# Gathering the u and v rows of the PEER experts by separate transfers into separate rings

### Which function is being tuned?

```python
def _peer(h, w_q, sub_keys, u_tab, v_tab):
    def chunk_fn(hc):                                   # 128 tokens
        ...
        cand_i = (i1[..., :, None] * N_KEYS + i2[..., None, :]).reshape(hc.shape[0], PEER_HEADS, PEER_TOPK * PEER_TOPK)
        top_s, pos = lax.top_k(cand_s, PEER_TOPK)
        idx = jnp.take_along_axis(cand_i, pos, axis=-1)
        g = jax.nn.softmax(top_s, axis=-1)
        u = jnp.take(u_tab, idx, axis=0)
        act = jax.nn.gelu(jnp.einsum('chkd,cd->chk', u, hc).astype(F32), approximate=False)
        w = (g * act).astype(hc.dtype)
        return jnp.einsum('chk,chkd->cd', w, jnp.take(v_tab, idx, axis=0))
```

### Which lines change?

The table `uv` is no longer made; the two tables are passed as they are. Each unit has two gathers of 128 rows of 4 KB instead of one of 128 rows of 8 KB. The v gather of a unit is issued four units behind its u gather. A u slot is free after VectorE's dot, a v slot after TensorE's product, both tested for every unit. The index tile has three buffers, since v still reads the older one. SBUF use of the rings is unchanged.

```diff
-        ring = s.sb("ring", [P, RING, ROW])
+        u_ring, v_ring = s.sb("u_ring", [P, RING, D]), s.sb("v_ring", [P, RING, D])
...
-        idx = [s.sb(f"idx{u}", [P, TOPK], U32) for u in range(2)]
+        idx = [s.sb(f"idx{n}", [P, TOPK], U32) for n in range(3)]
...
             def _(pool):
-                for g in range(N):
-                    u = g % 2
-                    pool.wait_ge(idx_done, g + 1)
-                    for k in range(TOPK):
-                        if k % BATCH == 0:
-
-                            pool.wait_ge(row_used, g * TOPK + k + BATCH)
-
-                            pool.sem_inc(slots_granted, 1)
-                        pool.indirect_dma_start(
-                            out=ring[:, k % RING, :], out_offset=None, in_=a["uv"],
-                            in_offset=bass.IndirectOffsetOnAxis(ap=idx[u][:, k:k + 1], axis=0)).then_inc(row_in[k % RING], 16)
+                def gather(table, to, n, landed):
+
+                    g, k = divmod(n, TOPK)
+                    pool.indirect_dma_start(
+                        out=to[:, n % RING, :], out_offset=None, in_=a[table],
+                        in_offset=bass.IndirectOffsetOnAxis(ap=idx[g % 3][:, k:k + 1], axis=0)).then_inc(landed[n % RING], 16)
+
+                for n in range(N * TOPK + LAG):
+                    if n < N * TOPK:
+                        if n % TOPK == 0:
+                            pool.wait_ge(idx_done, n // TOPK + 1)
+                        if n >= RING:
+
+                            pool.wait_ge(dot_done, n - RING + 3)
+                        gather("peer_u", u_ring, n, u_in)
+                    if n >= LAG:
+
+                        pool.wait_ge(row_used, n - LAG + 1)
+                        gather("peer_v", v_ring, n - LAG, v_in)
...
-                        dve.wait_ge(row_in[k % RING], g * (TOPK // RING * 16) + (k // RING + 1) * 16)
+                        dve.wait_ge(u_in[k % RING], g * (TOPK // RING * 16) + (k // RING + 1) * 16)
...
                             for k in range(j * BATCH, (j + 1) * BATCH):
+                                pe.wait_ge(v_in[k % RING], g * (TOPK // RING * 16) + (k // RING + 1) * 16)
                                 for h in range(2):
                                     last = nc.tensor.matmul(acc[:, h, :], diag[:, k % RING, :],
-                                                            ring[:, k % RING, D + h * HALF:D + (h + 1) * HALF],
+                                                            v_ring[:, k % RING, h * HALF:(h + 1) * HALF],
```

More of the change, by code:

```diff
@@ L61 @@
 EXPERTS = NK * NK
-ROW = 2 * D
 RING = 8
+LAG = 4
 BATCH = 2
@@ L1216, in peer @@
             s.sem(n) for n in ("gelu_done", "weight_done", "diag_done", "tile_ps", "var_done", "root_done", "x_out"))
-        held, slots_granted, iota_in = s.sem("held"), s.sem("slots_granted"), s.sem("iota_in")
-        row_in = [s.pool_dma_sem(f"row_in{k}") for k in range(RING)]
+        held, iota_in = s.sem("held"), s.sem("iota_in")
+        u_in, v_in = ([s.pool_dma_sem(f"{n}{k}") for k in range(RING)] for n in ("u_in", "v_in"))
         wq_in = [s.sem(f"wq_in{h}") for h in range(PH)]
@@ L1298, in route_pairs, with route_experts @@
                     nc.vector.tensor_scalar(neg_max[:, u:u + 1], top[2][:, 0:1], -1.0, None, ALU.mult).then_inc(max_done, 1)
-                def route_experts(u):
+                def route_experts(u, g):
                     grid = [P, TOPK, TOPK]
@@ L1309, in route_experts @@
                     steps.link(dve, nc.vector.tensor_scalar(key[0][:], key[0][:], float(NK), float(layer * EXPERTS), ALU.mult, ALU.add))
-                    nc.vector.tensor_tensor(idx[u][:], key[0][:], key[1][:], ALU.add).then_inc(idx_done, 1)
+                    nc.vector.tensor_tensor(idx[g % 3][:], key[0][:], key[1][:], ALU.add).then_inc(idx_done, 1)
                 def route_share(u, g):
@@ L1319, in dot_batch @@
                     for k in range(j * BATCH, (j + 1) * BATCH):
-                        dve.wait_ge(row_in[k % RING], g * (TOPK // RING * 16) + (k // RING + 1) * 16)
+                        dve.wait_ge(u_in[k % RING], g * (TOPK // RING * 16) + (k // RING + 1) * 16)
                         dve.wait_ge(dot_done, g * TOPK + (k + 1))
-                        nc.vector.scalar_tensor_tensor(product[k % 2], ring[:, k % RING, 0:D], 1.0, h2b[tu][:], ALU.mult, ALU.mult,
+                        nc.vector.scalar_tensor_tensor(product[k % 2], u_ring[:, k % RING, :], 1.0, h2b[tu][:], ALU.mult, ALU.mult,
                                                        accum_out=dots[u][:, k:k + 1]).then_inc(dot_done, 1)
@@ L1336, in _ @@
                     route_pairs(u, u)
-                    route_experts(u)
+                    route_experts(u, u)
                     route_share(u, u)
@@ L1357, in _ @@
                             elif j == NJ - 1 and more:
-                                route_experts(u)
+                                route_experts(u, g + 2)
                         if more:
@@ L1544, in layout @@
         i["lru_lambda"][0].reshape(2, NB, LB).transpose(2, 1, 0)], -1)
-    uv = np.concatenate([i["peer_u"], i["peer_v"]], -1).reshape(DEPTH * EXPERTS, ROW)
     wq = i["peer_w_q"].reshape(DEPTH, KC, P, PH, 2 * NK).transpose(0, 3, 2, 1, 4)
@@ L1558, in layout @@
         "gains": gains, "attn_w_out": i["attn_w_out"][0], "peer_wq": wq,
-        "sub_keys": i["peer_sub_keys"].transpose(0, 3, 1, 2), "uv": uv,
+        "sub_keys": i["peer_sub_keys"].transpose(0, 3, 1, 2), "peer_u": i["peer_u"].reshape(-1, D), "peer_v": i["peer_v"].reshape(-1, D),
         "rope": rope_tables(), "rot": rope_rotation(), "eye": np.eye(P, dtype=np.float32), "iota": np.arange(TOPK, dtype=np.float32)}.items()}
```

### What does the profiler show before the change?

One profiled execution on the slowest core, in us unless ns is written; L12 is line 12 of the kernel. 1 busy time (PEld: TensorE's weight loads), 2 busy tenths in 40 slices (PEclk: granted clock), 3 DMA queues, 4 the chain that ended last, 5 costly groups with the idle time before them and its releaser, 6 DMA issues. The chain is left out here.

```text
span 4538.5 us, 36568 instructions
## 1 busy us (share of the span) xinstructions
PE 3655.6 (81%) x9400; PEld 1721.9 (38%) x9400; DVE 3139.6 (69%) x7133; ACT 1307.0 (29%) x3048; POOL 1525.1 (34%) x1380
## 2 busy tenths in 40 slices
PE   8899678887887887887887777886887887887776
PEld 1355244343343333433432234444433433433232
DVE  6488556777777777777777764634777777777775
ACT  0298312222222222222222221321222222222221
POOL 0011013443443443444444440001444444444443
PEclk9899789998999998999999999998999999999999
DMA  9433248999999999999999992115999999999998
GB/s 410 157 100 140 91 190 357 414 410 375 416 402 366 403 394 373 395 404 372 397 408 375 413 415 93 63 52 224 385 406 407 373 400 415 368 406 397 384 412 342
DMA packets 227210, 1509.87 MB, mean 333 GB/s; under 512 B 24980, under 2 KB 37604, under 8 KB 56420
## 3 DMA queue, kind: packets, MB, share of 16 engines
q0 software_dynamic: 191616, 1368.48, 74.4%
q1 hardware_dynamic: 33288, 133.19, 7.6%
q10 hardware_dynamic: 2112, 6.03, 0.4%
HBM read 1481.03 MB, written 26.57 MB: 332 GB/s over the span
## 5 line engine op out<-in xcount | busy, mean ns | idle before, releaser
L1510 PE MATMUL peer_acc<-peer_ring,peer_diag 128*128 128x512 f32 x5120 | 2478.6, 633 | 663.6 <-ACT peer_diag L1387 663.2
L1269 POOL DMA_INDIRECT peer_ring<-in_uv,peer_idx x1280 | 1472.7, 1151 | 2014.7 <-PE peer_acc L1510 1604.1
L1323 DVE SCALAR_TENSOR_TENSOR peer_product<-peer_ring,peer_h2b 128x1024 f32<-128x1024 f32 x1280 | 1567.2, 1240 | 520.9 <-DMA peer_ring<-in_uv,peer_idx 507.0
L1510 PEld LDWEIGHTS peer_acc<-peer_ring,peer_diag 128*128 128x128 f32 x5120 | 996.0, 201 | 1978.8 <-issue 1050.9
L1380 ACT ACTIVATE peer_gelu<-peer_dots 128x2 f32<-128x2 f32 x640 | 130.4, 204 | 1919.7 <-DVE peer_product L1323 1919.1
L1387 ACT ACTIVATE peer_diag<-eye_sb,peer_weight 128x128 f32<-128x128 f32 x1280 | 443.8, 394 | 146.7 <-DVE peer_weight L1329 145.5
L1464 PE MATMUL peer_scorer<-peer_wq,peer_h2Tb 128*128 128x256 f32 x1280 | 308.0, 387 | 27.8 <-DMA peer_keys<-in_sub_keys 27.8
L1464 PEld LDWEIGHTS peer_scorer<-peer_wq,peer_h2Tb 128*128 128x128 f32 x1280 | 247.8, 195 | 120.3 <-issue 92.4
L1329 DVE TENSOR_TENSOR peer_weight<-peer_gelu,peer_share 128x2 f32<-128x2 f32 x640 | 103.4, 162 | 257.1 <-ACT peer_gelu L1380 257.1
L435 PE MATMUL lru_ps<-lru_hT,lru_wx 128*128 128x512 f32 (+1 forms) x640 | 214.1, 491 | 1.2 <-ACT lru_hT L325 1.2
L1096 PE MATMUL post_ps<-out_w,post_mt 128*128 128x512 f32 x368 | 163.9, 606 | 32.7 <-DMA post_mt<-mixed_scratch 32.7
(11 more groups left out here) (173 smaller groups left out, 2648.4 us busy)
## 6 DMA issues: line engine op xcount, KB each, us to landing
mod_w<-in_mod_w SPq DMA_DIRECT2D x24, 2048.0 KB, 15.9
peer_ring<-in_uv,peer_idx POOLq DMA_INDIRECT x1280, 10.3
peer_wq<-in_peer_wq SPq DMA_DIRECT2D x16, 1024.0 KB, 14.0
lru_wx<-in_w_in SPq DMA_DIRECT2D x10, 1024.0 KB, 5.0
projected_scratch<-lru_h POOLq DMA_DIRECT2D x20, 384.0 KB, 2.6
out_w<-in_lru_w_out SPq DMA_DIRECT2D x1, 5120.0 KB, 21.8
h_scratch<-post_h2b POOLq DMA_DIRECT2D x10, 512.0 KB, 2.9
h2T_scratch<-post_h2Tb POOLq DMA_DIRECT2D x10, 512.0 KB, 2.9
```

The source lines that it names most:

```text
L1269: pool.indirect_dma_start(out=ring[:, k % RING, :], out_offset=None, in_=a["uv"], in_offset=bass.IndirectOffsetOnAxis(ap=idx[u][:, k:k + 1 ...
L1323: nc.vector.scalar_tensor_tensor(product[k % 2], ring[:, k % RING, 0:D], 1.0, h2b[tu][:], ALU.mult, ALU.mult, accum_out=dots[u][:, k:k + 1 ...
L1510: last = nc.tensor.matmul(acc[:, h, :], diag[:, k % RING, :], ring[:, k % RING, D + h * HALF:D + (h + 1) * HALF], start=False, stop=False)
```

### How fast was the old version?

| | |
|---|---|
| time, median of 3 runs | 4545.38 us (4536.51 to 4557.13) |
| time of the profiled execution | 4540.16 us |
| its span | 4538.5 us |
| busy: PE, DVE, POOL, ACT | 81%, 69%, 34%, 29% |
| indirect gathers | 1280; POOL busy 1472.7 us with them, mean 1151 ns; median 10.3 us from issue to landing |
| queue of the gathers | 74.4% of 16 DMA engines' span, 1368.48 MB |
| HBM, mean of the span | 332 GB/s |

### Faster or slower?

New time over old: 1.0159, so slower.

The changed kernel takes 4616.63 us in the median of four runs (4610.43 to 4621.6), the kernel before 4541.51 us beside it: a ratio of 1.0159, 95% interval 1.013 to 1.0188, or 75 us more. The profiled execution took 4616.62 us, its span 4614.8 us.

The account below looks back on a forecast made before the run. The prediction took the DMA engines to bound the peer stages, with POOL's issuing close behind and overlapping. 4545 + 333 us, less some tens won back by the deeper look-ahead, gave 4865 us, 8 times in 10 between 4680 and 5050.

Parts of the forecast that it names:

- The DMA engines set the pace: Peer stages: the gather queue alone fills 96.2% of the 16 engines, 2.68 us a unit, while VectorE and POOL wait.
- 4 KB rows cost 2.84 us of DMA time a unit instead of 2.59, +333 us: Peer gathers: at the attention loads' 369 GB/s, 2.94 us a unit at the old share, +333 us over 1280 units.
- close to being a second limit: POOL's issuing in the peer stages: two gathers make 2.9 us a unit, alone +0.22 us a unit, +280 us.
- The two limits overlap, they don't add: Peer stages: the DMA cost of +333 us and POOL's issuing cost of +280 us are not summed.
- the DMA term: The +333 us in the sum, for 4 KB rows taking 0.26 us more a unit over 1280 units.
- The freer u ring and the lag: Peer rings: earlier release of u slots and the deeper look-ahead win back a few tens of us.
- The way to a faster kernel, 4455 us: Peer stages: 4 KB rows as good as 8 KB, two issues in 2.48 us, idle 3% closed; faster by over 0.5%: 9%.

### Why the prediction missed

The forecast was slower, at 4865 us (4680 to 5050); measured were 4616.6 us, 75 us more and not 320. The size was four times too large. The direction held, but through another mechanism than the one that carried the sum, so there was luck in it.

The main cause of the 75 us: each unit now needs two gathers issued by GpSimd, and that issuing sets the pace. Between 1300 and 2650 us GpSimd spent 1015.5 us in 983 gathers and 295 us in the 0.30 us gaps behind them, 97% of the stretch. Taking half of the bytes away while keeping the issues left the kernel no faster (4737.4 us), and the same bytes with one issue a unit took 4128.5 us. Keeping the changed kernel whole, but feeding VectorE's dot from PSUM so that it no longer holds GpSimd up, brought it to 4537.4 us, level with the kernel before (ratio 0.9994); whether the kernel before would gain from the same move was not tried. The Trainium skill, SBUF — State Buffer, section Who interferes with whom, states that a VectorE instruction with two SBUF inputs contends with a GpSimd instruction that reads SBUF; by that rule, the traces agree: 98 of 107 gathers that began inside such a dot were long in the kernel before, 111 of 165 in the changed one and 123 of 155 with half rows, and none of 275 and 301 once one input lay in PSUM. A gather reads its 128 indices from SBUF; that it is this read which waits was not tested by itself. The same section infers that a tensor-tensor instruction leaves descriptor generation, GpSimd's part in issuing a DMA, alone; for these gathers the measurement decides: the 21 that began inside a tensor-tensor step of 128x256 in the changed kernel all ended 0.80 to 0.82 us after its end.

Step by step:

- **"The DMA engines set the pace" before: fits the traces.** The gather queue filled 96.2% of the engines' time, and GpSimd waited 638.1 of 1350 us for slots. The kernel before with half of its bytes, one gather a unit still, took 4128.5 us against 4544.6: the bytes were its limit.
- **4 KB rows cost 2.84 us of DMA time a unit instead of 2.59, +333 us: wrong, and the step that failed.** (At a share of 96.2% the 2.84 us are 2.95 us a unit and not 2.94, which changes nothing.) I took 369 GB/s from a few attention loads of the kernel before, a short burst, and from its busy share, and carried it over to a full queue. In a full queue 4 KB rows ran at a flat 409 GB/s, 2.56 us a unit; 8 KB rows, from 2450 to 2650 us of the kernel before, ran at 415 GB/s, 2.53 us. So the smaller rows cost about 0.04 us of DMA time a unit and not 0.25. The share misled: 98.2% in the changed kernel, though its gathers landed in 6.3 us, against 12.9 us once the queue was really full. The Trainium skill, DMA: Bandwidth & Descriptors, section Why small descriptors are slow (HBM only), gives about 3 cycles per packet beside one per 32 bytes; an estimate from that section is 131 cycles for 4 KB and 2 x 131 against 259 for 8 KB, 1.2% more. The measured 409 against 415 GB/s, 1.5%, agrees.
- **GpSimd "close to being a second limit", 2.9 us a unit, +280 us: the right mechanism, put second, and mis-sized.** It was the first limit. The term took the old mean of 1.15 us a gather; it measured 1.03, and 2 x 1.03 + 2 x 0.30 = 2.67 us, with 0.08 us of waiting 2.75. Before, 107 of 299 gathers began inside a dot; in the changed kernel, where they follow one another almost without a pause, 165 of 588 did. A mean that holds such waits belongs to the rhythm in which it was measured.
- **"The two limits overlap, they don't add": held,** as a unit took 2.75 us, GpSimd's 2.67 and 0.08 of waiting, with the DMA engines' 2.56 under them; but the sum took the DMA term, the wrong one.
- **The freer u ring and the lag give back "a few tens of us": too small.** With the split alone, old ring and old release, the kernel took 4701.0 us; the separate rings and the lag together are worth 84 us. Which of the two brings it was not tested.
- **The way to a faster kernel, 4455 us, did not come about** (3% of 3400 us is 102 us, so its own sum gives 4443). It asked for three things. That 4 KB rows run as well as 8 KB rows was nearly true, 409 against 415 GB/s. That the rings close the idle 3% of the DMA time did not hold: the gather queue's share rose to 98.2%, but the rate fell from 392 to 384 GB/s. Two issues in 2.48 us came with the dot's input moved to PSUM, and even then the kernel stopped at 4537.4 us, where the DMA engines are full at 409 GB/s.

### What carries over to other kernels?

Splitting a gather costs an issue and hardly any bandwidth (409 against 415 GB/s): here 1.24 us of GpSimd per 128 rows, whether a row has 2, 4 or 8 KB, so count issues times 1.24 us against the unit's time first. Whether the DMA engines are the limit is read from the rate and from the time to landing against a stretch with a full queue, and not from the busy share. Where gathers are issued without a pause, look at what VectorE reads: a long instruction with both inputs in SBUF holds a gather that starts inside it until 0.80 us after its end, and moving one input of the dot to PSUM took 79 us off this kernel.

### What did the runs show of the hardware?

- A gather of 128 rows took 0.94 us of GpSimd with rows of 2 KB, 4 KB and 8 KB, and 0.30 us passed to the next.
- Begun inside a dot with two SBUF inputs, a gather ended 0.80 us after that dot's end, so up to 2.0 us in all. Of the 54 in the changed kernel that began inside one and were not long, 23 began with at most 0.19 us of it left, so that there was next to nothing to wait for, and 31 in its first 0.04 us. Of the nine in the kernel before, four had at most 0.15 us left and five began in the dot's first 0.03 us. With 1.26 us and more of the dot to come these weren't held: the gather had come first, or nearly so.
- A gather begun inside a tensor-tensor step of 128x256 with both inputs in SBUF ended 0.80 to 0.82 us after that step's end, 21 of 21 in the changed kernel.
- Less data made a kernel slower: 4737.4 us with half rows against 4616.6 us with full ones, with gathers of 1.08 us in the mean against 1.03.
- The gather queue's busy share was 68.0% for 254.03 MB in 1150 us (221 GB/s, landing 5.3 us), 98.2% in 1350 us for 514.90 MB (381 GB/s, landing 6.3 us) and 98.6% for 528.62 MB (392 GB/s, landing 12.9 us): the share does not follow the rate in proportion.
